# A decoder step: its dense SwiGLU layer as Strassen block products on token halves of 144

### What does this kernel compute?

```python
def swiglu(x, w1, w3, w2):
    h = jax.nn.silu(jnp.einsum('btd,df->btf', x, w1)) * jnp.einsum('btd,df->btf', x, w3)
    return jnp.einsum('btf,fd->btd', h, w2)
...
x <- LN(ALPHA*x + mix(x)); x <- LN(ALPHA*x + swiglu(x, w1, w3, w2))     # layer 0
```

### What does the change do?

The dense FFN's up panels and the first three down panels are computed with seven block products in place of eight. Each operand is cut in two by two: weights into quarters (contraction half k, output block b), tokens and channels into quarters with `TH` = 144 tokens. Sums and differences of weight quarters are made by DVE from each panel as it arrives (`weight_sum`, `down_weight_sum`: four of 128x1024, or 128x1408, per panel, one of them in place in the panel's slot), those of X once (`x_sums`), and those of `hid` every second panel (`hidden_sums`). Products p1, p2, p5, p6, p3, p7, p4 (d1 to d7 in the down panels) accumulate in pairs in PSUM; DVE and ACT build the four output quarters from them: s1 and s5 are copies by ACT; u2, c12, u3, c21 are sums by DVE. `h11` and `rest` are DVE's products of SwiGLU, `g11` and `silu` ACT's. Down panel 3 stays as it was. The first LayerNorm's halves are 144 and 144. SP's order changes: down panel 0 is asked for ahead of up panel 3, down panel 1 after the last up panel; slots 8 to 10 hold weight sums meanwhile.

```diff
+TH = T // 2
+TOKEN_HALVES = slice(0, TH), slice(TH, T)
+LN_HALVES = TOKEN_HALVES, HALVES, HALVES
...
+                        if n == 3:
+                            down_in(0)
...
-                    sp.wait_ge(S["out_ps"], HALF_OUT)
-                    for m in range(4):
-                        if m > 1:
-                            sp.wait_ge(S["down_ps"], m - 1)
...
+                    sp.wait_ge(S["up_ps"], NUP)
+                    down_in(1)
+                    for m in range(2, 4):
+                        sp.wait_ge(S["down_ps"], m - 1)
+                        down_in(m)
...
-                    up_tile(0, 0, 0, first)
-                    mean(0, 1, out[0], out[1] + HALF_OUT)
-                    up_tile(0, 0, 1, first)
...
-                    for n in range(1, 11):
-                        if n >= 2:
-                            pe.wait_ge(S["ffn_h"], n - 1)
...
+                    def product(bank, w, x, opens):
+                        for k in range(KH):
+                            last = pe.matmul(PS[:, bank, 0:TH], w[:, k], x(k), start=opens and k == 0, stop=k == KH - 1,
...
+                    def up_p5(n):
+                        pe.wait_ge(S["w_sums"], 4 * n + 1)
+                        pe.wait_ge(S["x_sums"], 1)
+                        if n:
+                            pe.wait_ge(*ffn("ffn_dv", "c12", n - 1))
+                        for j in range(2):
+                            last = product(6 + j, UPSUM[n % 2][0][:, j], lambda k: TU[:, 0, k], True)
...
+                    def up_p3(n):
+                        pe.wait_ge(S["w_sums"], 4 * n + 4)
+                        pe.wait_ge(S["x_ready"], 2 * KT)
+                        pe.wait_ge(*ffn("ffn_ac", "s5", n))
+                        for j in range(2):
+                            last = product(6 + j, UPSUM[n % 2][2][:, j], lambda k: X[:, KH + k, second], False)
...
+                    def up_p4(n):
+                        pe.wait_ge(S["x_sums"], 4)
+                        pe.wait_ge(*ffn("ffn_dv", "u3", n))
+                        for j in range(2):
+                            last = product(4 + j, quarter(n, j, KH, 1), lambda k: TU[:, 3, k], False)
                         last.then_inc(S["up_ps"], 1)
...
+                    up_p1(0)
+                    up_p1(1)
+                    up_p2(0)
+                    up_p2(1)
+                    for n in range(NUP):
+                        if n < 2:
+                            up_p5(n)
+                            up_p6(n)
+                            up_p3(n)
+                            up_p7(n)
+                        else:
+                            up_p1(n)
+                            up_p5(n)
+                            up_p6(n)
+                            up_p2(n)
+                            up_p7(n)
+                            up_p3(n)
+                        up_p4(n)
...
+                    def half_sum(i):
+                        def x(k):
+                            pe.wait_ge(S["h_sums"], 4 * (k // 2) + i + 1)
+                            return T3D[k // 2][:, k % 2] if i == 2 else TD[i][:, k]
...
+                        ffn_done(long_product(a, w[:, 0::2, 0:P], hidden(ffn("ffn_dv", "h11", NUP - 1), 0, first), True), "ffn_pe", "d1", m)
+                        pe.wait_ge(S["w_sums"], 4 * (NUP + m) + 1)
+                        ffn_done(long_product(c, DNSUM[:, 0], half_sum(0), True), "ffn_pe", "d5", m)
+                        pe.wait_ge(S["w_sums"], 4 * (NUP + m) + 2)
+                        ffn_done(long_product(b, DNSUM[:, 1], half_sum(1), True), "ffn_pe", "d6", m)
+                        pe.wait_ge(*ffn("ffn_dv", "ds1", m))
+                        ffn_done(long_product(a, w[:, 1::2, 0:P], hidden((S["ffn_h"], NUP), 1, first), False), "ffn_pe", "d2", m)
+                        pe.wait_ge(S["w_sums"], 4 * (NUP + m) + 3)
+                        pe.wait_ge(*ffn("ffn_dv", "du2", m))
+                        ffn_done(long_product(b, w[:, 0::2, P:256], half_sum(2), False), "ffn_pe", "d7", m)
+                        pe.wait_ge(S["w_sums"], 4 * (NUP + m) + 4)
+                        pe.wait_ge(*ffn("ffn_dv", "ds5", m))
+                        ffn_done(long_product(c, DNSUM[:, 2], hidden((S["ffn_h"], NUP), 1, second), False), "ffn_pe", "d3", m)
+                        pe.wait_ge(*ffn("ffn_dv", "du3", m))
+                        long_product(b, w[:, 1::2, P:256], half_sum(3), False).then_inc(S["down_ps"], 1)
...
-                    for n in range(11):
...
+                    for n in range(NUP):
                         if n >= 2:
-                            act.wait_ge(S["ffn_h"], n - 1)
-                        f(sil[:, 2 * h:2 * h + 2], PS[:, 4 * h:4 * h + 2, 0:T], ACT.Silu).then_inc(S["up_silu"], 1)
+                            up_s1(n)
+                        act.wait_ge(*ffn("ffn_pe", "p5", n))
+                        if n:
+                            act.wait_ge(*ffn("ffn_dv", "c21", n - 1))
+                        ffn_done(f(S5B, PS[:, 6:8, 0:TH], ACT.Copy), "ffn_ac", "s5", n)
+                        act.wait_ge(*ffn("ffn_pe", "p2", n))
+                        ffn_done(f(hid[:, 2 * n, 0:TH], PS[:, 2 * (n % 2), 0:TH], ACT.Silu), "ffn_ac", "g11", n)
+                        act.wait_ge(*ffn("ffn_dv", "c21", n))
+                        rest = OV[:, 2 * n * T + TH:2 * n * T + 2 * T]
+                        ffn_done(f(rest, CB[:, 0].rearrange("p a t -> p (a t)"), ACT.Silu), "ffn_ac", "silu", n)
...
+            def weight_sum(n, i):
+                w, (s1, s2, s4) = UPB[n % 2], UPSUM[n % 2]
+                a11, a12, a21, a22 = (w[:, :, k:k + KH, b:b + P] for b in (0, P) for k in (0, KH))
+                if i == 0:
+                    for j, s in enumerate(UP_SLOTS[n % 2]):
+                        v.wait_ge(full[s], loaded["up", n, j])
+                    tt(s1, a21, a22, AD).then_inc(S["w_sums"], 1)
+                if i == 1:
+                    v.wait_ge(S["w_sums"], 4 * n + 1)
+                    tt(s2, s1, a11, SU).then_inc(S["w_sums"], 1)
+                if i == 2:
+                    tt(a21, a11, a21, SU).then_inc(S["w_sums"], 1)
+                if i == 3:
+                    v.wait_ge(S["w_sums"], 4 * n + 2)
+                    tt(s4, a12, s2, SU).then_inc(S["w_sums"], 1)
...
+            def down_weight_sum(m, i):
+                w = WD[m % 2]
+                s1, s2, s4 = (DNSUM[:, k] for k in range(3))
...
+                    for j, s in enumerate(DOWN_SLOTS[m % 2]):
+                        v.wait_ge(full[s], loaded["down", m, j])
+                    tt(s1, a21, a22, AD).then_inc(S["w_sums"], 1)
...
+                sig(tt(t1, b12, b11, SU), S["h_sums"], 4 * g + 1)
+                sig(tt(t2, b22, t1, SU), S["h_sums"], 4 * g + 2)
+                tt(T3D[g], b22, b12, SU).then_inc(S["h_sums"], 1)
+                tt(t4, b21, t2, SU).then_inc(S["h_sums"], 1)
...
+                if l == 0:
+                    for i in range(4):
+                        weight_sum(0, i)
...
-                    for n in range(11):
...
-                        tt(hid[:, 2 * n:2 * n + 2, :], sil[:, 2 * h:2 * h + 2], PS[:, 4 * h + 2:4 * h + 4, 0:T], M
-                           ).then_inc(S["ffn_h"], 1)
...
+                    sig(tt(t1, x12, x11, SU), S["x_sums"], 1)
+                    sig(tt(t2, x22, t1, SU), S["x_sums"], 2)
...
+                    def later_sum(n, i):
+                        if n + 1 < NUP:
+                            weight_sum(n + 1, i)
+                        else:
+                            down_weight_sum(0, i)
+
+                    def up_c12(n):
+                        v.wait_ge(*ffn("ffn_pe", "p3", n))
+                        v.wait_ge(*ffn("ffn_dv", "u2", n))
+                        ffn_done(tt(CB[:, :, 0], CB[:, :, 0], PS[:, 6:8, 0:TH], AD), "ffn_dv", "c12", n)
+
+                    def up_u3(n):
+                        v.wait_ge(*ffn("ffn_pe", "p7", n))
+                        ffn_done(tt(CB[:, :, 2], S1B[n % 2], PS[:, 4:6, 0:TH], AD), "ffn_dv", "u3", n)
...
+                    for n in range(NUP):
...
+                        v.wait_ge(*ffn("ffn_ac", "s1", n))
+                        v.wait_ge(*ffn("ffn_pe", "p6", n))
+                        ffn_done(tt(CB[:, :, 0], S1B[n % 2], PS[:, 4:6, 0:TH], AD), "ffn_dv", "u2", n)
+                        if n < 2:
+                            up_c12(n)
+                        later_sum(n, 0)
+                        v.wait_ge(*ffn("ffn_ac", "g11", n))
+                        ffn_done(tt(hid[:, 2 * n, 0:TH], hid[:, 2 * n, 0:TH], PS[:, 2 * (n % 2) + 1, 0:TH], M), "ffn_dv", "h11", n)
+                        up_u3(n)
+                        later_sum(n, 1)
+                        if n >= 2:
+                            up_c12(n)
+                        v.wait_ge(*ffn("ffn_ac", "s5", n))
+                        v.wait_ge(*ffn("ffn_dv", "u3", n))
+                        tt(CB[:, :, 2], CB[:, :, 2], S5B, AD)
```

(20 more changed lines are left out.)

263 lines of the change are left out of this document (192 added, 71 removed).

### Where does the old version spend its time?

The page is one execution under the profiler, slowest core; times in us unless marked ns, Lnnn a source line. Parts: engine busy times, 40 slices in busy tenths (PEclk is TensorE's granted clock), DMA queues, the critical chain, the costliest instruction groups (busy, mean ns, idle before and its releaser), DMA issues.

```text
span 1075.6 us, 21017 instructions
## 1 busy us (share of the span) xinstructions
PE 1055.8 (98%) x9683; PEld 751.8 (70%) x9683; DVE 323.3 (30%) x684; ACT 170.5 (16%) x360; POOL 76.6 (7%) x94
## 2 busy tenths in 40 slices
PE   9999999999999999999999999999999999999995
PEld 6786766987777777897876767854556566566553
DVE  5654644320000000137546443532011010110125
ACT  1332223120000000024232222220000000000011
POOL 1010122000000000000010310041000020000020
PEclk9999999999999999999998999999999999999998
DMA  9352239123344602403421345889999999999972
GB/s 345 125 197 79 79 122 355 51 79 115 120 156 157 264 30 108 191 1 111 175 107 40 105 160 200 329 316 356 402 405 422 398 393 402 424 421 405 410 273 102
DMA packets 36542, 240.08 MB, mean 223 GB/s; under 512 B 4769, under 2 KB 8097, under 8 KB 16737
## 3 DMA queue, kind: packets, MB, share of 16 engines
q1 hardware_dynamic: 26896, 216.40, 51.4%
q0 software_dynamic: 6416, 19.52, 5.2%
q10 hardware_dynamic: 3136, 2.75, 0.8%
HBM read 228.60 MB, written 13.07 MB: 225 GB/s over the span
## 4 chain that ended last, share of the span: by engine, by line
PE 95%; DVE 3%; ACT 1%; DMA 1%; issue 1%; SPq 0%; DVEq 0%
PE ps L593 94%; PE ps L596 1%; DMA up_slots<-in_w_in 1%; DVE overlay L1733 0%; ACT overlay L1378 0%; DVE tables L2269 0%; DVE tables L2352 0%; DVE x L1738 0%; DVE overlay L1999 0%; DVE overlay L1869 0%; DVE up_slots L1840 0%; DVE mix_or_moe L1867 0%; DVE overlay L1868 0%; DVE tables L2276 0%; ACT x L1378 0%
## 5 line engine op out<-in xcount | busy, mean ns | idle before, releaser
L593 PE MATMUL ps<-x,up_slots 128*128 128x288 f32 (+2 forms) x1712 | 406.4, 394 | 1.4 <-ACT x L1378 0.8
L593 PEld LDWEIGHTS ps<-x,up_slots 128*128 128x128 f32 x1712 | 307.5, 190 | 86.1 <-issue 10.1
L593 PE MATMUL ps<-up_slots,mix_or_moe 128*32 128x352 f32 (+2 forms) x3248 | 246.2, 451 | 1.6 <-issue 1.6
L593 PEld LDWEIGHTS ps<-up_slots,mix_or_moe 128*32 128x32 f32 (+2 forms) x3248 | 123.7, 111 | 115.2 <-issue 29.6
L593 PE MATMUL ps<-overlay,up_slots 128*128 128x288 f32 (+2 forms) x824 | 150.2, 344 | 1.0 <-ACT overlay L1378 1.0
L593 PEld LDWEIGHTS ps<-overlay,up_slots 128*128 128x128 f32 x824 | 128.3, 191 | 22.6 <-ACT overlay L1378 1.9
L593 PE MATMUL ps<-overlay,tables 128*32 128x256 f32 (+4 forms) x2020 | 126.9, 375 | 0.3 <-ACT overlay L1378 0.3
L593 PEld LDWEIGHTS ps<-overlay,tables 128*32 128x32 f32 (+2 forms) x2020 | 88.3, 114 | 35.8 <-issue 3.4
L1378 ACT ACTIVATE overlay<-ps 128x288 f32<-128x288 f32 (+3 forms) x77 | 33.4, 434 | 387.5 <-PE ps L593 387.5
L2308 DVE TENSOR_TENSOR mix_or_moe<-mix_or_moe,ps 128x352 f32<-128x352 f32 x24 | 11.2, 517 | 180.3 <-PE ps L593 180.3
L521 POOL TENSOR_TENSOR up_slots<-mix_or_moe,tables 32x2048 f32<-32x2048 f32 x6 | 21.7, 3620 | 541.7 <-ACT mix_or_moe L1378 541.7
(11 more groups left out here) (282 smaller groups left out, 618.2 us busy)
## 6 DMA issues: line engine op xcount, KB each, us to landing
up_slots<-in_moe_w SPq DMA_DIRECT2D x64, 1408.0 KB, 16.8
overlay<-in_moe_w SPq DMA_DIRECT2D x21, 1536.0 KB, 16.8
...
```

What stands on the lines that cost most here:

```text
L593: return pe.matmul(o, lhsT, rhs, start=start, stop=stop)
```

### How long did it take before?

| | |
|---|---|
| median of three runs | 1088.63 us (1088.26 to 1089.41) |
| span of the profiled execution, first to last instruction | 1075.6 us |
| what lies around the span (median less span) | 13.0 us |
| PE busy | 1055.8 us (98%) |
| DVE, ACT, POOL busy | 323.3, 170.5, 76.6 us |
| granted PE clock, mean | 0.992 |
| layer 0: mixer and projection / up panels / down panels | about 0 to 214, 214 to 389, 389 to 476 us |
| layer 1: mixer / experts to the end | about 476 to 690, 690 to 1076 us |

### What did the forecast say?

PE's passes were taken to bound the FFN. Passes saved, 25.7 us, less 5.0, 4.9 and 3.6 us of waits and 1.6 us of clock gave 10.6 us gained: 1088.6 to 1078 us, range 1070 to 1086.

### What happened to the run time?

Run time went down by 0.96%.

The changed kernel takes **1077.6 us**, the one before 1088.5 us in the same comparison. The 1077.6 is a median of four executions; three took 1076.5, 1077.2 and 1078.1 us (median 1077.2), and a fourth, disturbed, took twice as long and is left out of the ratio. The ratio is 0.9904, 95% interval 0.9885 to 0.9924: **faster by 1.0%**, small, but clear of no change. Forecast were 1078.0 us, 1070 to 1086.

A forecast was written before the change was run, and what follows sets the result against it.

The forecast's parts named there:

- item 1: Panel 0 behind the first LayerNorm: p5 waits 2.5 us for sums of X; small waits of 0.7 and 0.9 us.
- item 2: p4 of up panels 0 and 1 waits for u3, behind the next panel's sum on DVE: 0.9 and 2.0 us.
- items 1 and 2, net of what goes: LayerNorm through up panel 1: new waits of 7.0 us less 2.0 us of old ones, 5.0 us lost.
- item 3: p4 of up panel 2 waits because panel 3's weights land behind down panel 0's: 4.9 us lost.
- item 4: d7 of down panels 0 and 1 waits for the next panel's transfers and sum: 1.8 us each, 3.6 lost.
- item 5: Clock fall at up panel 2's wait, taken at half the cost of a fall: 1.6 us, between nothing and 3.2.
- floor: Rival on PE passes: a minimum time above their tokens; at 130 ns a pass the change gains nothing; chance 0.06.
- the 7.7: Up panels: the next panel's transfers land 7.7 us after the panel before began.
- the 10.2: Down panels: the next panel's three transfers land 10.2 us after the panel before began, at worst.
- falls at several waits: Rival: clock falls at several new waits, 3.2 us each; three falls give 1086 us, chance 0.08; more, 0.05.
- if the clock falls in more than one place: Sign against the forecast, which expected granted clock below 1.00 only around up panel 2.
- The profiled span is 1075.6 us and the median 13.0 us longer; I subtract from both alike: Whole kernel: the 10.6 us gain was subtracted from span and median alike, 1088.6 to 1078 us.

The follow-up runs named there:

- second profile: The changed kernel run again with no edit, timed beside the kernel before: 1076.41 us, ratio 0.9899 to before; FFN 256.35 us.
- Experiments 2: Late transfer: on the changed kernel, SP asks for down panel 0 behind up panel 8's transfers; 1065.63 us, ratio 0.9817 to before.
- 3: On the changed kernel, down panel 0 is asked for right behind up panel 3's two transfers, not ahead; 1069.22 us, one run.
- experiment 4: On the changed kernel, DVE makes du2 ahead of the next down panel's first weight sum; 1072.48 us, ratio 0.9879 to before.
- 5: On the changed kernel, down panel 0 asked for behind up panel 8 and du2 ahead of the next sum; 1065.33 us, ratio 0.9803 to before.
- 7: On the late transfer, the four weight sums of up panels 2 to 6 are done twice; 1070.36 us, one run; FFN 248.53 us.
- 8: On the late transfer, every up product streams 128 of its 144 tokens; panels follow at 12.50 or 12.51 us.
- 9: On the late transfer, up panels 4, 6 and 8 stream 112, 96 and 64 of 144 tokens; 1.79 us for 16 passes at each width.
- 1: The kernel before, run again with no edit: 1085.95 us, ratio 0.9996.

### Why was the prediction right, and where it was not?

| step | predicted | measured |
|---|---|---|
| pass of 144 tokens, ns | 123.6 | 122.5 |
| up panel / down panel without waits, us | 13.84 / 19.03 | 13.73 / 18.86 |
| item 1, behind the LayerNorm | 2.5 | 2.40 |
| item 1, small waits | 0.7 + 0.9 | 0.45 + 0.19 |
| item 2, p4 of panels 0 and 1 | 0.9, 2.0 | 0.64, 1.59 |
| items 1 and 2, net of what goes | 5.0 | 4.6 |
| item 3, p4 of panel 2 (panel 3 lands after) | 4.9 (14.5) | 5.82 (15.8) |
| item 4, d7 of down panels 0 and 1 | 1.8, 1.8 | 2.09, 0.66 |
| item 5, clock | 1.6 | 1.56; some 4.5 in the second profile |
| weight sum on DVE | 1.23 | 1.22 |
| sum | 10.6 | FFN 12.1 and 9.8; medians 10.8 and 10.6 |

The net of items 1 and 2 is taken as the prediction took it: from 199.87 to c21 of panel 1 at 253.25 is 53.38 us against 52.64 before, though the two panels' passes are 3.9 us shorter. By starts the first profile's FFN adds up: 27.5 us gained by passes, less 4.6, less 7.5 in panel 2 (item 3 and its clock) and less 3.2 in the down panels, is 12.2, near the 12.1 measured.

**What held.** PE's passes were what the stage waited for, and each wait stood where the order of one engine put it. Experiments 2 and 3 show that SP's order makes item 3 and its clock fall, experiment 4 that DVE's order makes item 4; each edit took off what it was to take off within 0.8 us of the FFN once the clock's falls and the change in d7's waits are counted, and they add (5). DVE's work is hidden under panels 3 to 10, with room for most of a second set of sums (7).

**What was luck.** That the sum came out within 0.2 us of the medians' difference. The passes gave 1.9 us more than forecast and items 1, 2 and 4 cost 0.8 us less, item 3 cost 0.9 to 1.1 more, and the clock's falls take 1.6 us of the FFN in one profile and 4.5 in the other; the FFN's gain of 12.1 or 9.8 us lies on either side of the 10.6.

**The pass.** The size was 1.1 ns off, 1.9 us on 1694 passes, because I took the middle between 128 and 160 tokens and 128 stand on a floor (8, 9). From 160 and 288 alone, (242.5 - 135.6) / 128 = 0.835 ns a token and 2.0 ns besides, 144 would have been 122.2. The Trainium skill (TensorE: Matmul & The Clock Gate, Wait — 56ns, not 53.3ns?) has a fixed cost of about 2.5 ns for each matmul at the higher clock. The 2.0 of this trace are near it. The rival "floor" named the right mechanism: my argument against it, that passes of 128 follow each other at 111.6 ns under loads of 190, was itself a row on the floor. It did not decide, since 144 tokens lie above it. The Trainium skill (TensorE: Matmul & The Clock Gate, LDWEIGHTS) has a load take its columns divided by 1.2, in ns, by which an estimate for 128 is 106.7. The 111.6 measured lie 5 ns above, the loads' own rows last 190 ns, and no run here shows whether it is the load that sets the floor. The Trainium skill's 25 ns for a pair of load and matmul, by which the prediction had an estimate of 1120 us, do not show here: the time is 1077.6.

**Item 3** was 0.9 us too small. The bytes moved at 401 to 442 GB/s, as I had taken them, but panel 3's sum starts 1.3 us later than bytes and overhead made it, 1.7 us after the transfers' bytes were through (267.1); where its transfers stand first it is 9.0 us and not 7.7. A panel earlier the 7.7 was nearly right: in the late transfer's run panel 1 began at 240.36 (p4 of panel 0 starts at 238.40 and takes 1.96) and panel 2's sum starts at 248.18, 7.8 us after it.

**Item 4** averages 1.4, not 1.8: down panel 1 landed 10.9 us after the panel before it began (394.94 - 384.06), down panel 2 9.4, around the 10.2 that I took for both.

**The clock.** Of nine profiles with the wait of 2.4 us or more behind the LayerNorm five have a fall of the clock at it; all three with the wait of 5.8 us have one. Behind d7's wait of 2.05 us it fell once (3). So the rival "falls at several waits" is partly true, and by the prediction's own sign ("if the clock falls in more than one place") the second profile, with two falls in the FFN, speaks against it. A fall costs 1.5 to 1.7 us behind the shorter wait and 1.6 to 3.0 behind the longer, not 3.2, since part of it lies on the wait. That is why it stayed within the range.

**The failed step** is "The profiled span is 1075.6 us and the median 13.0 us longer; I subtract from both alike". What lies around a span is 1.9 us; some 10 us of the rest are two stalls in the experts that the first profile lacked (1). The difference survived this because the change leaves that stage alone (the experts take 378.9 us in the second profile of before, 380.8 and 379.1 in the two of the changed kernel): had the gain been read off the two spans, it would have been -0.5 us.
